# Rounding the last operand of block 0 ahead of the next weights, and forming the MLP's operand sums on VectorE

### Which function is being tuned?

```python
y = jnp.einsum("bse,ed->bsd", jnp.concatenate([y_mlstm, y_conv], axis=-1), w_out[layer])
x = x + rms_norm(y, post_mix_norm_w[layer])

h2 = rms_norm(x, pre_mlp_norm_w[layer])                              # (1, 2048, 1024)
a = jax.nn.relu(jnp.einsum("bsd,df->bsf", h2, w_ff1[layer]))         # 1024 -> 4096
m_out = jnp.einsum("bsf,fd->bsd", a * a, w_ff2[layer])               # 4096 -> 1024
x = x + rms_norm(m_out, post_mlp_norm_w[layer])
```

### What does the change do?

The four sums of the pairs 0 to 6 are issued on VectorE, in the loop's turns 4, 6, ... 16, right behind the evacuation of the pair's second chunk; those of pair 7 stay on GpSimd. In phase C the operand P5 of block 0 is rounded in slot (0, 1), behind P4 and ahead of the weights that this slot rounds, instead of in slot (0, 2).

```diff
-        def combine_h2(pool, m):
-            pool.wait_ge(sem["h2_ev"], 4 * (m + 1))
+        def combine_h2(eng, engine, m):
+            eng.wait_ge(sem["h2_ev"], 4 * (m + 1))
             if m >= 1:
-                pool.wait_ge(sem["h2_out"][1], 16 * m)
-            nc.gpsimd.tensor_tensor(quad(3), quad(7), quad(2), ALU.add).then_inc(sem["h2_comb"], 1)
-            pool.wait_ge(sem["h2_comb"], 4 * m + 1)
-            nc.gpsimd.tensor_tensor(quad(4), quad(3), quad(0), ALU.subtract).then_inc(sem["h2_comb"], 1)
-            nc.gpsimd.tensor_tensor(quad(5), quad(0), quad(7), ALU.subtract).then_inc(sem["h2_comb"], 1)
-            pool.wait_ge(sem["h2_comb"], 4 * m + 2)
-            nc.gpsimd.tensor_tensor(quad(6), quad(1), quad(4), ALU.subtract).then_inc(sem["h2_comb"], 1)
+                eng.wait_ge(sem["h2_out"][1], 16 * m)
+            engine.tensor_tensor(quad(3), quad(7), quad(2), ALU.add).then_inc(sem["h2_comb"], 1)
+            eng.wait_ge(sem["h2_comb"], 4 * m + 1)
+            engine.tensor_tensor(quad(4), quad(3), quad(0), ALU.subtract).then_inc(sem["h2_comb"], 1)
+            engine.tensor_tensor(quad(5), quad(0), quad(7), ALU.subtract).then_inc(sem["h2_comb"], 1)
+            eng.wait_ge(sem["h2_comb"], 4 * m + 2)
+            engine.tensor_tensor(quad(6), quad(1), quad(4), ALU.subtract).then_inc(sem["h2_comb"], 1)
...
         def gpsimd(pool):
...
-                if c >= 5 and c % 2 == 1:
-                    combine_h2(pool, (c - 5) // 2)
+                if c == NCH + 3:
+                    combine_h2(pool, nc.gpsimd, NPAIR - 1)
...
         def vector(dve):
...
                 if 3 <= c < NCH + 2:
                     do["evacuate_h2"](c - 3)
+                if 4 <= c <= NCH and c % 2 == 0:
+                    combine_h2(dve, nc.vector, (c - 4) // 2)
                 if 2 <= c < NCH + 1:
                     do["sum_squares"](c - 2)
...
-    x_first_act = {(0, 1): "P4", (0, 2): "P5"}
-    x_first_dve = {(0, 1): ("P7", "P4"), (0, 2): ("P5",)}
+    x_first_act = {(0, 1): ("P4", "P5")}
+    x_first_dve = {(0, 1): ("P7", "P4", "P5")}
...
         def slot(s, g):
-            if (g, s) in x_first_act:
-                high_x(act, x_first_act[(g, s)], 0)
+            for op in x_first_act.get((g, s), ()):
+                high_x(act, op, 0)
```

### Where does the old version spend its time?

One profiled execution on the slowest core, in us unless ns is written; L12 is line 12 of the kernel. 1 busy time (PEld: TensorE's weight loads), 2 busy tenths in 40 slices (PEclk: granted clock), 3 DMA queues, 4 the chain that ended last, 5 costly groups with the idle time before them and its releaser, 6 DMA issues. The chain is left out here.

```text
span 2105.5 us, 26456 instructions
## 1 busy us (share of the span) xinstructions
PE 2063.3 (98%) x9843; PEld 1717.8 (82%) x9843; DVE 1440.9 (68%) x1979; ACT 912.0 (43%) x1545; POOL 415.3 (20%) x252
## 2 busy tenths in 40 slices
PE   7999999999999999899999999999999999999998
PEld 5897878878788888688888788888788888888887
DVE  6797999989567777876667866666654536634286
ACT  5632334343445444655545644554432313313163
POOL 0000000000002322333322322332263144400012
PEclk9999999999999999999999999999999999999999
DMA  5031212113656875854455655445766455443376
GB/s 202 15 97 51 70 40 81 51 32 110 191 170 204 264 225 164 269 182 137 147 165 183 232 165 159 138 144 172 256 230 247 169 201 190 169 167 135 140 251 219
DMA packets 253118, 338.53 MB, mean 161 GB/s; under 512 B 11584, under 2 KB 193600, under 8 KB 239168
## 3 DMA queue, kind: packets, MB, share of 16 engines
q1 hardware_dynamic: 220352, 315.80, 45.2%
q10 hardware_dynamic: 32384, 20.98, 3.1%
q0 software_dynamic: 256, 0.07, 0.0%
HBM read 225.58 MB, written 111.21 MB: 160 GB/s over the span
## 5 line engine op out<-in xcount | busy, mean ns | idle before, releaser
L1861 PE MATMUL psum<-x_hi,w_hi_P 128*128 128x512 f32 x896 | 350.4, 391 | 11.6 <-DVE x_lo L1805 10.1
L2079 PE MATMUL psum<-w_hi,hid_hi 128*128 128x512 f32 x896 | 348.7, 389 | 2.1 <-DVE hid_lo L1957 2.1
L1861 PE MATMUL psum<-x_hi,w_lo_P 128*128 128x512 f32 x896 | 349.6, 390 | 0.0
L1861 PE MATMUL psum<-x_lo,w_hi_P 128*128 128x512 f32 x896 | 349.5, 390 | 0.0
L2079 PE MATMUL psum<-w_hi,hid_lo 128*128 128x512 f32 x896 | 348.6, 389 | 0.0
L2079 PE MATMUL psum<-w_lo,hid_hi 128*128 128x512 f32 x896 | 348.5, 389 | 0.0
L1957 DVE TENSOR_TENSOR hid_lo<-hid_raw,hid_hi 128x1024 fp32r<-128x1024 f32 x112 | 174.1, 1592 | 211.7 <-ACT hid_hi L1952 211.6
L1774 POOL TENSOR_TENSOR w_raw<-w_raw 128x512 f32<-128x512 f32 x128 | 182.9, 1453 | 406.2 <-DVE w_lo_P L1787 385.6
L1952 ACT ACTIVATE hid_hi<-hid_raw 128x1024 fp32r<-128x1024 f32 x112 | 112.9, 1051 | 343.3 <-DMA hid_raw<-scratch_hid 343.3
L1787 DVE TENSOR_TENSOR w_lo_P<-w_raw,w_hi_P 128x512 fp32r<-128x512 f32 x224 | 184.8, 837 | 106.9 <-ACT w_hi_P L1783 104.0
L1783 ACT ACTIVATE w_hi_P<-w_raw 128x512 fp32r<-128x512 f32 x224 | 136.6, 627 | 252.3 <-PE psum L1861 248.6
(11 more groups left out here) (280 smaller groups left out, 3763.2 us busy)
## 6 DMA issues: line engine op xcount, KB each, us to landing
scratch_hid<-stage SPq DMA_DIRECT2D x224, 256.0 KB, 3.6
hid_raw<-scratch_hid SPq DMA_DIRECT2D x56, 1024.0 KB, 4.8
w_raw<-in_w SPq DMA_DIRECT2D x52, 1024.0 KB, 5.0
w_grain<-in_w SPq DMA_DIRECT2D x48, 512.0 KB, 5.0
x_raw<-scratch_h2s SPq DMA_DIRECT2D x14, 1024.0 KB, 8.0
w_raw<-in_w_in SPq DMA_DIRECT2D x22, 512.0 KB, 3.6
scratch_h2s<-h2s SPq DMA_DIRECT2D x8, 1280.0 KB, 9.3
scratch_qk<-qout ACTq DMA_DIRECT2D x16, 512.0 KB, 2.9
```

The costliest lines, as they stand in the source:

```text
L1861: mm = nc.tensor.matmul(psum[:, bank_1(op, g), :], l, r, start=kt == 0 and i == 0, stop=kt == 3 and i == 2)
L2079: mm = nc.tensor.matmul(psum[:, bank, :], l, r, start=f == 0 and k == 0, stop=f == NFP - 1 and k == 2)
```

### How long did it take before?

| | |
|---|---|
| time, median of 3 runs | 2108.37 us (2108.05 to 2111.43) |
| the profiled execution's own time, and its span | 2107.27 us, 2105.5 us |
| TensorE busy | 2063.3 us, 98% |
| VectorE busy | 1440.9 us, 68% |
| ScalarE busy | 912.0 us, 43% |
| GpSimd busy | 415.3 us, 20% |
| TensorE idle before the first MLP products, until a low part of an operand is there (L1861 on L1805) | 10.1 us in 8 waits |
| TensorE idle from 640 to 860 us, until VectorE | 4.7 us in 3 waits |
| low part of a 128x512 tile on VectorE (L1508) with GpSimd idle | 0.68 us |

### Faster or slower?

The edit hardly moved the run time (+0.22%).

| | before | after |
|---|---|---|
| time, median of 12 runs each | 2109.23 us (2107.02 to 2112.82) | 2114.18 us (2109.16 to 2116.8) |
| ratio, 95% interval | | 1.0022 [1.0014, 1.0029] |
| the profiled execution's own time, and its span | 2107.27, 2105.5 us | 2112.53, 2110.7 us |
| VectorE busy | 1440.9 us | 1447.1 us |
| GpSimd busy | 415.3 us | 376.6 us |

A forecast was written before the change was run, and what follows sets the result against it. The prediction took TensorE as the bound in the mixer's loop, with VectorE's chain close behind. It summed 2108.4 + 6 (loop) - 4 (join) = 2110.4 us and predicted 2110 us, range 2103.5 to 2117.

The forecast's parts named there:

- The loop: Mixer's loop: sums on VectorE cost 1.0 us per chunk on a chain without slack, over six chunks, plus 6 us.
- ScalarE's squares come 2.3 us later: Mixer's loop: four sums, about 2.7 us, ahead of ScalarE's row sum delay the second half's squares by about 2.3 us.
- 1.3 us of it returns: Mixer's loop: GpSimd's sums no longer run beside VectorE's low part and small sum, so about 1.3 us comes back.
- The join: Handover from mixer's loop to MLP: 1.5 - 3.7 - 1.5 = -3.7 us, rounded to -4.
- the seventh set of sums: At the join with the MLP: it delays the first rounded operands by about 1.5 us.
- the evacuation of the last chunk coming earlier: At the join: TensorE meets this evacuation after the last operand of block 0; it moves forward by about 3.7 us.
- a clock that recovers: At the join: granted clock was 0.89; with a shorter idle some returns, about 1.5 us.
- within 0.2%: Whole kernel: time stays within 0.2% of the kernel before; chance 0.54.
- The way to the other side: Whole kernel: the loop absorbs the four sums, only the join's gain stays, giving 2103.5 us; no separate chance given.

### Why was the prediction right on the direction and the loop, and wrong on the join?

**Main cause of the outcome.** The kernel takes 4.6 us more (ratio 1.0022 [1.0014, 1.0029]) because in seven turns of the mixer's loop the four operand sums stand on VectorE ahead of the row sum on which ScalarE's queue hangs. With the sums moved alone the kernel took 1.0029 [1.0017, 1.0040] of the time before. With the sums on VectorE as well, but behind the row sum and the first half's post scale, it took 0.9991 [0.9982, 0.9999]. The two intervals don't meet: place, not work, costs 6.5 us. In the traces the waits for the head outputs in the loop went from 3.5 to 8.0 us with the sums ahead, and to 2.8 us with the sums behind.

**The loop, forecast at plus 6 us by 1.0 us in each of six turns.** The mechanism held. The forecast was that ScalarE's squares come 2.3 us later and 1.3 us of it returns where GpSimd no longer slows VectorE. The sums take 2.6 us, and the squares come 2.0 us later, since ScalarE had waited 0.47 us for TensorE at that point. 0.9 us returns, as the low part of the gated branch takes 0.68 us instead of 1.24 and the small sum 0.51 instead of 0.87. Both terms were 0.3 to 0.4 us too large, and it is luck that their difference of 1.0 us came out. TensorE, which had no slack there, waits 0.94 to 0.96 us in four turns. In the other two the kernel before had waited already: in one 2.31 us, behind GpSimd's sums of the weights, which became 2.33 us, and in the last 1.22 us, which became 1.90. So the waits grew by 4.5 us, not 6 (the loop as a whole lost 4.9 us in the profiled executions): the term was counted over six turns where only five had something to lose. With the sums moved alone the time rose by 6.1 us, in which the join's first products and the clock are included.

**The join, forecast at minus 4 us: this step failed.** The join is where the loop hands over to the MLP. The forecast was made of plus 1.5 for the seventh set of sums, minus 3.7 for the evacuation of the last chunk coming earlier, and minus 1.5 for a clock that recovers. Measured, the earlier rounding of the last operand gave 0.8 us by itself (0.9996 [0.9987, 1.0004]) and about 1.5 us on top of the sums (1.0029 to 1.0022, with intervals that overlap), where minus 5.2 had been counted for it. Three things were off:
- The wait was moved, not removed. TensorE's wait of 3.94 us for the operand became one of 2.99 us at the next gate, that is, the next thing it needs: the evacuation of the last chunk. With the rounding changed alone, 3.9 us became 3.5. The prediction named this gate and still counted 3.7 us of gain past it. The evacuation started at 889.89 us against 889.41, while the loop ended 3.5 us later, so it moved by 3.0 us; the two low parts of weights just ahead of it took 2.86 us instead of 1.77, beside GpSimd's sums of the weights. With the evacuation ahead of these low parts the wait went, and the time fell to 1.0010 [1.0001, 1.0019]. That is 2.5 us less, about as much as the two intervals together leave open.
- The seventh set of sums did make TensorE wait, 1.8 us for the second operand and 0.8 us for h, against 0.8 us before. But with this set left on GpSimd the time went only to 1.0019 [1.0011, 1.0028], since the wait for the evacuation then grew to 4.1 us. It is a delay ahead of a gate, and the traces show no separate term.
- No clock came back, and at the gate it took. The stretch from 870 to 900 us did rise from 0.89 to 0.94, but TensorE now also ran at the lower level behind the longer last wait of the loop, and from 840 to 900 us the granted clock was 0.94 in both kernels. Where the low clock lay counts more. In the kernel before it ended ahead of the gate (0.50 from 885 to 890 us, 0.96 from 890 to 895), and VectorE reached the evacuation without waiting for TensorE, so it cost nothing there. After, it lay behind the gate (0.66 from 890 to 895 us) and cost 1.6 us in nine matmuls, which leaves 1.4 of the 3.0 us. With the rounding changed alone, 3.4 us gained at the gate became 0.6 in the same way. These two remainders are close to the 1.5 and 0.8 us measured. The reading is worked out from the profiled executions; no run separates it.

**The whole.** 2110 us was forecast, slightly slower, against 2114.18 measured. 0.9 us of the difference is the kernel before, which took 2109.23 us in the comparison and 2108.37 in the runs that the forecast started from. The sums, with their seventh set, were forecast at plus 7.5 us and took 6.1 when moved alone; the earlier rounding was forecast at minus 5.2 and gave 1.5 on top of them. The two errors, 1.4 and 3.7 us, have opposite signs, so the total came nearer than its terms. The most likely outcome, at 0.54, was "within 0.2%"; 0.22% was measured, on the side that had 0.30, and the interval of 0.14 to 0.29% reaches over that border. The way to the other side, in which the loop absorbs the sums and only the join's gain of 3.7 us stays, was put at 2103.5 us, but 2108.4 minus 3.7 is 2104.7.

**What stays open.** Behind the join the profiled execution lost 3.1 us in places that the change doesn't touch, about as much as two dips of the clock cost, near 1200 and 1515 us. At the first, the execution before had the same waits and no dip. At the second, TensorE waits for the low part of the hidden values (L1957 of the kernel before): 1.7 us in the kernel before and 1.0 us with the rounding changed alone, both without a dip, and 2.1 to 2.5 us with a dip in all five kernels that have sums on VectorE. Why this wait is longer there is open. Whether the change makes such dips more frequent, no run separates: the kernel with the sums behind the row sum had both dips too, and its median is the lowest of all. The mean granted clock over all executions was 0.9953 after (12 of them) and 0.9959 and 0.9954 in the kernel before (32 and 15), which doesn't tell them apart. What the sums in their good place are worth without the new rounding was not run either: both together gave 1.9 us, the rounding alone 0.8.

### What carries over to other kernels?

When work moves to an engine with idle time, ask in front of what it will stand in that engine's queue, and whom those instructions feed: 2.6 us of sums cost about 1 us of TensorE per turn in front of a 0.15 us row sum, and nothing a few instructions later, in a hole where the engine waited anyway. And when a wait is taken away, write down the next thing that the waiting engine needs and when that comes; the gain ends there, and delays ahead of that point are not added to it. A low clock ahead of such a point can be free, and behind it every slow matmul counts.

### What did the runs show of the hardware?

VectorE and GpSimd slow each other where both read SBUF. A 128x512 low part with both inputs in SBUF took 1.24 us beside GpSimd's sums and 0.68 us without them, and a 128x1 sum took 0.87 us against 0.16. A sum of GpSimd (L1240 at 862.95 us) took 2.27 us beside VectorE's low parts, against 1.27 in the loop. By the Trainium skill, "SBUF — State Buffer", section "Who interferes with whom", an operation of VectorE with two SBUF inputs contends with a GpSimd operation that reads SBUF, and by its section "Summary: rules for kernel authors" the second to issue waits until the first has finished. The trace agrees: in the kernel before, the small sum that starts at 765.56 us ends at 766.43, and the sum of GpSimd that runs beside it ends at 766.41.

```profile
765.15 1.26 POOL L1238 TENSOR_TENSOR h2s<-h2s 128x512 f32<-128x512 f32 x1
```

TensorE's clock reacts to short waits, and not each time. In the execution after, a wait of 2.52 us at 1201 us, at the end of four within 15 us, was followed about 1 us later by matmuls at the lower level, which take 0.63 us and start 0.43 us apart, against 0.39 and 0.23 us at full clock:

```profile
1201.04 0.47 PE L1863 MATMUL psum<-x_hi,w_hi_P 128*128 128x512 f32 x1 [2.52 <-DVE x_lo L1807]
1202.05 0.59 PE L1863 MATMUL psum<-x_lo,w_hi_P 128*128 128x512 f32 x1
1202.44 0.63 PE L1863 MATMUL psum<-x_hi,w_lo_P 128*128 128x512 f32 x1
```

Before, the same place had the same waits and the clock stayed at 1.00 (1200 to 1260 us):

```profile
1198.95 0.47 PE L1861 MATMUL psum<-x_hi,w_hi_P 128*128 128x512 f32 x1 [2.57 <-DVE x_lo L1805]
```

Such a dip costs about 1.8 us here, as much as the effects under study, so single executions can't be compared at this scale; the intervals can.
